# Up projection in the loop: the two 512-column products of a unit block first, then its two 256-column ones

**Trace summary.** How to read it: one execution, slowest core, us unless ns; L and a number is a source line. 1 busy time by engine, 2 the same in 40 slices (tenths; PEclk the granted TensorE clock), 3 DMA queues, 4 the chain that set the end, 5 groups by cost and what they waited for, 6 DMA issues and landing times.

```text
span 333.5 us, 4702 instructions
## 1 busy us (share of the span) xinstructions
PE 326.1 (98%) x1687; PEld 272.5 (82%) x1687; DVE 223.5 (67%) x318; ACT 183.1 (55%) x258; POOL 23.2 (7%) x33
## 2 busy tenths in 40 slices
PE   7999999999999999999999999999999999999994
PEld 3788888887888889988888888888888888888883
DVE  2788899576985488767546565575465655756853
ACT  3795965578555638634543445345434453645841
POOL 4032540000700000000000000000000000000000
PEclk9999999999999999999999999999999999999999
DMA  8797686743435362764655666556566555560012
GB/s 257 241 394 266 189 243 190 252 138 107 147 94 183 112 200 107 247 196 166 210 188 182 196 189 187 193 158 216 189 176 199 190 191 188 161 211 10 0 43 85
DMA packets 27326, 59.13 MB, mean 177 GB/s; under 512 B 3448, under 2 KB 4528, under 8 KB 27312
## 3 DMA queue, kind: packets, MB, share of 16 engines
q1 hardware_dynamic: 27296, 58.93, 54.9%
q10 hardware_dynamic: 16, 0.00, 0.0%
HBM read 57.88 MB, written 1.05 MB: 177 GB/s over the span
## 4 chain that ended last, share of the span: by engine, by line
PE 96%; DMA 2%; ACT 0%; DVE 0%; SPq 0%; issue 0%; DVEq 0%
PE ps L979 19%; PE ps L980 19%; PE ps L983 19%; PE ps L1247 16%; PE ps L1248 8%; PE ps L1226 3%; PE ps L1001 3%; DMA w_raw<-in_w_in 2%; PE ps L1007 1%; PE ps L1315 1%; PE ps L1314 1%; PE ps L1313 1%; PE ps L1160 1%; PE ps L1084 1%; PE ps L1109 1%; PE ps L1207 1%
## 5 line engine op out<-in xcount | busy, mean ns | idle before, releaser
L863 DVE TENSOR_TENSOR w_lo<-w_raw,w_hi 128x1024 fp32r<-128x1024 f32 x56 | 68.5, 1225 | 58.6 <-ACT w_hi L514 58.4
L514 ACT ACTIVATE w_hi<-w_raw 128x1024 fp32r<-128x1024 f32 x56 | 59.3, 1061 | 76.5 <-PE ps L1248 41.2
L560 DVE TENSOR_TENSOR w_lo<-w_raw,w_hi 128x1024 fp32r<-128x1024 f32 x50 | 63.0, 1271 | 26.0 <-ACT w_hi L305 25.8
L1247 PE MATMUL ps<-act_hl,w_hi 128*128 128x512 f32 x224 | 79.4, 398 | 0.0
L305 ACT ACTIVATE w_hi<-w_raw 128x1024 fp32r<-128x1024 f32 x50 | 52.6, 1058 | 35.6 <-PE ps L983 32.6
L1248 PE MATMUL ps<-act_hl,w_lo 128*128 128x256 f32 x224 | 62.9, 281 | 0.0
L979 PE MATMUL ps<-w_hi,mix_hi 128*128 128x512 f32 x160 | 62.7, 392 | 0.0
L980 PE MATMUL ps<-w_lo,mix_hi 128*128 128x512 f32 x160 | 62.4, 390 | 0.0
L1247 PEld LDWEIGHTS ps<-act_hl,w_hi 128*128 128x128 f32 x224 | 42.1, 188 | 10.4
L983 PE MATMUL ps<-w_hi,mix_lo 128*128 128x512 f32 x160 | 49.9, 389 | 0.0
L979 PE MATMUL ps<-w_hi,act_hl 128*128 128x512 f32 x108 | 43.6, 404 | 0.0
(11 more groups left out here) (223 smaller groups left out, 332.2 us busy)
## 6 DMA issues: line engine op xcount, KB each, us to landing
w_raw<-in_w_up SPq DMA_DIRECT2D x32, 512.0 KB, 4.2
w_raw<-in_w_down SPq DMA_DIRECT2D x32, 512.0 KB, 4.3
w_raw<-in_w_in SPq DMA_DIRECT2D x24, 512.0 KB, 5.5
w_raw<-in_w_out SPq DMA_DIRECT2D x8, 512.0 KB, 3.6
w_raw<-in_w_ple_gate SPq DMA_DIRECT2D x8, 512.0 KB, 4.3
h<-in_x SPq DMA_DIRECT2D x2, 512.0 KB, 3.8
w_raw<-in_w_ple_proj SPq DMA_DIRECT2D x2, 512.0 KB, 5.1
out<-z SPq DMA_DIRECT2D x3, 256.0 KB, 2.0
```

What stands on the lines that cost most here:

```text
L514: nc.scalar.activation(w_hi[:, v % PAIRS, :], w_raw[:, v % RAW, :], ACT.Copy).then_inc(hi_done, 1)
L560: nc.vector.tensor_tensor(w_lo[:, v % PAIRS, :], w_raw[:, v % RAW, :], w_hi[:, v % PAIRS, :].bitcast(F32), ALU.subtract).then_inc(lo_done, 1)
L863: nc.vector.tensor_tensor(w_lo[:, v % PAIRS, :], w_raw[:, v % RAW, :], w_hi[:, v % PAIRS, :].bitcast(F32), ALU.subtract).then_inc(lo_done, 1)
L1247: nc.tensor.matmul(ps[:, nt, :], wh[:, k, u], act_hl[:, 2 * j + k, :, :], start=j == 0 and k == 0, stop=False)
```

**Starting point.**

- time, median of 3 runs: 335.34 us (334.73 to 335.42)
- the profiled execution: its time, its span: 335.27 us, 333.5 us
- TensorE matmul busy: 326.1 us, 98% of the span, 1687 instructions
- VectorE busy: 223.5 us, 67%
- ScalarE busy: 183.1 us, 55%
- DMA: 59.13 MB, mean 177 GB/s
- chain of work that ended last: TensorE 96%, DMA 2%
- share of that chain, line 1247 and line 1248: 16% and 8%
- granted TensorE clock over the span: 0.999

**Computes.**

```python
D_MODEL, SEQ, D_FF = 1024, 256, 4096
...
        f = rms_norm(h, g_ffn[i]) @ w_up[i]
        h = h + jnp.square(jax.nn.relu(f)) @ w_down[i]
```

**Modification.** In the loop's up projection, for each block of 128 hidden units, the two products with `w_hi` (for `k` = 0 and 1) are issued first, and then the two with `w_lo`. Before, the order was `w_hi`, `w_lo` for `k` = 0 and then `w_hi`, `w_lo` for `k` = 1. The products, their operands, their PSUM bank, the waits and the signal are the same.

```diff
                     u = slice(nt * P, (nt + 1) * P)
                     for k in range(2):
                         nc.tensor.matmul(ps[:, nt, :], wh[:, k, u], act_hl[:, 2 * j + k, :, :], start=j == 0 and k == 0, stop=False)
+                    for k in range(2):
                         mm = nc.tensor.matmul(ps[:, nt, 0:SEQ], wl[:, k, u], act_hi[:, 2 * j + k, :], start=False, stop=j == 3 and k == 1)
                 mm.then_inc(half_used, 1)
```

**Effect.** The kernel needs nearly the same time, 0.37% less.

The changed kernel took 334.0 us (median of 7 runs, 333.62 to 334.37) against 335.27 us of the kernel before on the same chip (7 runs, 334.72 to 335.42): a ratio of 0.9963, with a 95% interval of 0.9953 to 0.9972. That is 1.27 us, or 0.94 to 1.58 us by the interval. The profiled execution took 333.71 us, its span 332.0 us.

What follows compares the result with a forecast made beforehand. The prediction took TensorE to bound the kernel where the change acts: 112 unit blocks at 700 ns instead of 708 save 0.9 us, so 335.34 - 0.9 = 334.4 us, with 333.4 to 335.5 us in 8 of 10 cases.

Steps and rivals of the forecast that it cites:

- TensorE's starts are what counts, with room in the other engines: Loop's up projection: TensorE sets the time, every nanosecond between starts counts; ScalarE, VectorE and DMA can follow a per cent quicker.
- The sum by followers: Loop's up projection: pricing each product by the next one's length gives 700 ns per unit block instead of 708, 0.9 us less.
- The 240: Alternating up projection: ns from the start of a 512-column product to the 256-column product after it.
- the 114: Alternating up projection: ns from the start of a 256-column product to the next 512-column one.
- Nothing behind it moves: Behind the up projection: buffers are released with the last 256-column product as before, so nothing there moves.
- The strongest way to a slower kernel: Up projection: its 512-column product itself costs 240 ns; 720 ns a block, 1.3 us more, 336.7 us; slower by over 0.2%: 0.12.
- the way to no change: Up projection: the 8 ns belong to reading this line's operands in whatever order; nothing changes; within 0.2%: chance 0.34.
- The case that a lone switch costs nothing: Up projection: length alone counts, so a unit block takes 692 ns, 1.8 us less in all, 333.5 us.

**Why the prediction was right in its direction and near in size, and where its steps failed.**

**The main cause.** TensorE sets the time in the loop, and a stream of products that alternates between 512 and 256 columns runs slower than the same products at the rates that they have among their like. Among their like, 512 columns take 226.7 ns from start to start and 256 columns 120. A loop turn, up projection and down projection, lost 0.26 us to the alternation before the change (11.29 + 10.94 us, against 21.97 at those rates) and 0.05 us to the new order after it (11.14 + 10.89). Over the seven turns the traces show 1.4 us less; the runs measured 1.27 us, 0.94 to 1.58.

That it is the lengths was shown from two sides. With all products at 512 columns, and the weights still alternating between the high and the low part, a product took 226.7 ns on average and a turn's down projection 10.88 us: no loss. With both lengths kept alternating and both products fed from the high part of the weights, a turn took 11.29 and 10.94 us and the kernel 335.2 us: the whole loss. An order of long, short, short, long, which keeps each short product next to the long one with the same activations, took 333.9 us, within the spread of the change itself. A switch between the high and the low activations costs nothing either where the length stays: the up projection of the first group, ahead of the loop, makes such switches with 256 columns throughout and takes 120 ns a product.

**That TensorE's starts are what counts, with room in the other engines:** this held. The changed lines still have no idle time ahead of them, the granted clock is full in both profiles, and the time moved with the distances between starts.

**The sum by followers: 0.9 us less, 334.4 us.** The time came to 334.0 us, inside the range, but the prices did not hold, and that the sum came so near is in part luck. The prediction gave each product a price by the length of the next one, taken from streams of another order. From the traces, the mean over the turns two to seven in ns, beside the prices assumed:

| product, next product | assumed | before | after |
|---|---|---|---|
| 512, then 512 | 226 | none | 232.5 |
| 512, then 256 | 240 | 236.1 | 233.1 |
| 256, then 256 | 120 | none | 114.6 |
| 256, then 512 | 114 | 116.7 | 115.8 |

The 240, and by it the 114, were read from the rounded rows of a single pair (207.79 and 208.03 us); by the starts to the nanosecond this pair has 233 ns (207.794 and 208.027). In that stream the distance from a long start to the short one changes in a fixed cycle, 233, 241 and 236 ns, so that one pair is no price either. On average a long product in the changed stream costs 233 ns whatever follows it, and a short one 115. The sum for a unit block, two long products and two short ones, is 696 ns where 700 was forecast, because the errors of the two new pairs, 6 ns too low and 5 ns too high, nearly cancel; the rest comes from the long product before a short one, assumed 7 ns too high, and the short one before a long one, 2 ns too low. Before the change a block took 706 ns, not 708. The price is not one of two neighbours; it depends on the stream. By the assumed prices the up projection of a turn would take 11.20 us with two long and then two short products, 11.14 with four and four and 11.10 with eight and eight; it took 11.14, 11.20 and 11.15, so the prices also give the wrong order among the groupings.

**"Nothing behind it moves":** this was the step that missed a term. Only the release of buffers was thought of. The down projection gained 0.05 us in each turn, since its first products ran slow behind an alternating stream (the first ten took 2.33 us before and 2.28 us after). Over the loop that is about a quarter of the gain: 0.05 of 0.21 us a turn, or some 0.35 of 1.4 us. The up projection alone, which is what the sum of 0.9 us was for, gave 1.05 us in the traces.

**The strongest way to a slower kernel** that the prediction named, that 240 ns belong to this line's long product itself, is ruled out: the same line took 226.7 ns where all lengths were equal. So is the way to no change, that the loss belongs to reading this line's operands in any order. The case that a lone switch costs nothing, 692 ns a block and 333.5 us, is no nearer than the forecast: the 696 ns measured lie halfway between 692 and 700, and so does, nearly, the time.

**What stays open.** Why mixed lengths lose time is not shown. Weight loads that start late are not seen: in stretches of the alternating and of the even streams each load starts 2 to 5 ns after the product ahead of it. Nor is the loss a price per switch: eight long and then eight short products switch a quarter as often as two and two, and lose more. Taken over a turn, up and down, against 21.97 us at the rates of like products:

| long and short products in a run | loss in a turn | cycles in a turn | loss in a cycle |
|---|---|---|---|
| 1 and 1 (before) | 0.26 us | 32 | 8 ns |
| 2 and 2 (after) | 0.05 us | 16 | 3 ns |
| 4 and 4 | 0.15 us | 8 | 19 ns |
| 8 and 8 | 0.08 us | 4 | 20 ns |

With runs of four or eight a cycle costs some 20 ns; with runs of eight the first five long products lose 28 ns together and the first short ones gain 7. With runs of two a cycle costs 3 ns. That two loses least of the four is read from the traces; in device time only the gap to the order before is clear, and why two is best is not known.

**What to carry to other kernels.**

Where TensorE is the limit, read the distance from start to start of its products over a long stretch, and compare it with a stretch in which all products have one length; if a mix of lengths runs above that, try another order of the same products. Measure more than one grouping: here two and two lost least in the traces, and four and four gave about half of the gain away again (0.15 us lost in a turn, against 0.26 before and 0.05 with two and two). Look at the stretch behind the change too, and don't read the gain from a line's busy time, which fell by 9.1 us for the long products here while the kernel gained 1.3.

**What the runs showed of the hardware.**

Among their like, 512 columns take 226.7 ns and 256 columns 120 ns from start to start at full granted clock. The 256 columns by which they differ take 106.7 ns, 2.4 columns a nanosecond, as the full clock of 2.4 GHz would have it. At that rate the columns alone are 213.3 and 106.7 ns, so each product, with its own weight load, takes 13.3 ns more at either length. The Trainium skill, page "TensorE: Matmul & The Clock Gate", section "Back-to-back issue gap", gives N / 2.4 + 2.5 ns as the gap of an isolated matmul of N columns, not of a stream with weight loads; as an estimate from that page it would make 650 ns for the two long and two short products of a unit block. The traces here show 706 before and 696 after, and these decide.

A slow stretch can outlast its cause: the loss of the alternating products reached into the down projection behind them, whose products all have one length, and had gone after its first ten (2.33 us, where ten at 226.7 ns are 2.27; the 38 behind them took 8.61 us in every kernel measured here).
